# Eight more slots for the first batch of conditioning weights, in the space of the weight splits

**Profile.** One profiled execution on the slowest core, in us unless ns is written; L12 is line 12 of the kernel. 1 busy time (PEld: TensorE's weight loads), 2 busy tenths in 40 slices (PEclk: granted clock), 3 DMA queues, 4 the chain that ended last, 5 costly groups with the idle time before them and its releaser, 6 DMA issues.

```text
span 2453.7 us, 38201 instructions
## 1 busy us (share of the span) xinstructions
PE 2366.3 (96%) x15360; PEld 2050.1 (84%) x15360; DVE 1846.3 (75%) x2555; ACT 1144.3 (47%) x1613; POOL 296.4 (12%) x433
## 2 busy tenths in 40 slices
PE   5889999989999999999999999998999999999999
PEld 3578988888888888888887888888888888888888
DVE  2547875869999889888887685666999667766775
ACT  2333664355553455445544365535545345544553
POOL 3221321220101000110030121001010000000000
PEclk8899998999999999999999999999999999999999
DMA  9988786878989888998886876555897566656664
GB/s 309 339 287 276 254 269 221 283 236 251 299 283 319 281 258 262 295 299 256 258 271 216 270 247 217 178 170 180 251 299 228 192 189 189 190 191 190 190 191 147
DMA packets 450512, 596.90 MB, mean 243 GB/s; under 512 B 24172, under 2 KB 397984, under 8 KB 450080
## 3 DMA queue, kind: packets, MB, share of 16 engines
q1 hardware_dynamic: 394640, 392.47, 50.1%
q0 software_dynamic: 55296, 201.35, 25.4%
q10 hardware_dynamic: 400, 0.65, 0.1%
HBM read 592.30 MB, written 2.10 MB: 242 GB/s over the span
## 4 chain that ended last, share of the span: by engine, by line
PE 77%; DVE 12%; issue 4%; DMA 3%; ACT 3%; POOL 0%; ACTq 0%; DVEq 0%
PE bank L1096 77%; DVE wlo L1669 4%; DVE acc L1663 3%; DMA ada<-in_w_ada_dram 3%; ACT whi L1422 1%; DVE T L1688 1%; DMA rows<-in_b_ada_dram 0%; DVE yg L1695 0%; DVE yv L1695 0%; DVE r L1737 0%; DVE T L1752 0%; POOL ada L1065 0%; DVE yv L1696 0%; DVE mx L1705 0%; DVE yv L1701 0%
## 5 line engine op out<-in xcount | busy, mean ns | idle before, releaser
L1096 PE MATMUL bank<-hx,whi 128*128 128x512 f32 (+1 forms) x4480 | 1364.1, 364 | 5.4 <-ACT z L1422 2.8
L1669 DVE TENSOR_TENSOR wlo<-raw,whi 128x1024 fp32r<-128x1024 f32 (+2 forms) x774 | 908.0, 1178 | 457.3 <-ACT whi L1422 456.0
L1422 ACT ACTIVATE whi<-raw 128x1024 fp32r<-128x1024 f32 (+2 forms) x774 | 780.2, 1017 | 820.5 <-PE bank L1096 771.1
L1096 PE MATMUL bank<-hx,wlo 128*128 128x256 f32 x3840 | 1090.2, 284 | 28.8 <-DVE hx L1773 20.4
L1096 PEld LDWEIGHTS bank<-hx,whi 128*128 128x128 f32 x4480 | 804.5, 190 | 147.9 <-issue 10.7
L1096 PEld LDWEIGHTS bank<-hx,wlo 128*128 128x128 f32 x3840 | 733.4, 191 | 46.8 <-issue 21.7
L1096 PE MATMUL bank<-mx,whi 128*128 128x512 f32 (+1 forms) x2096 | 616.0, 358 | 0.6 <-DVE xT L1719 0.6
L1096 PE MATMUL bank<-mx,wlo 128*128 128x256 f32 x1728 | 488.7, 283 | 0.0
L1096 PEld LDWEIGHTS bank<-mx,whi 128*128 128x128 f32 x2096 | 373.4, 191 | 66.1 <-issue 8.9
L1065 POOL DMA_DIRECT2D ada<-in_w_ada_dram x384 | 237.2, 620 | 1483.1 <-DVE acc L1663 927.1
L1096 PEld LDWEIGHTS bank<-mx,wlo 128*128 128x128 f32 x1728 | 330.2, 191 | 1.8 <-issue 1.2
(11 more groups left out here) (163 smaller groups left out, 1269.7 us busy)
## 6 DMA issues: line engine op xcount, KB each, us to landing
ada<-in_w_ada_dram POOLq DMA_DIRECT2D x384, 512.0 KB, 5.9
raw<-in_ffn_w_up_dram SPq DMA_DIRECT2D x352, 512.0 KB, 4.6
raw<-in_ffn_w_down_dram SPq DMA_DIRECT2D x176, 512.0 KB, 4.3
raw<-in_w_in_dram SPq DMA_DIRECT2D x128, 512.0 KB, 5.0
raw<-in_w_out_dram SPq DMA_DIRECT2D x48, 512.0 KB, 4.2
raw<-in_w_out_dram SPq DMA_DIRECT2D x32, 256.0 KB, 4.0
raw<-in_mla_w_uq_dram SPq DMA_DIRECT2D x12, 384.0 KB, 4.8
raw<-in_mla_w_ukv_dram SPq DMA_DIRECT2D x6, 512.0 KB, 6.3
```

The costliest lines, as they stand in the source:

```text
L1096: return pe.matmul(out_, lhsT, rhs, start=start, stop=stop, skip_group_check=True)
L1422: return act.activation(out_, in_, ACT.Copy)
L1669: i_ = tt(dst, src, high.bitcast(F32), ALU.subtract)
```

**Old kernel.**

| | before |
|---|---|
| median of 3 runs | 2454.14 us (2452.26 to 2456.25) |
| profiled execution: time, span | 2455.87 us, 2453.7 us |
| TensorE matmul busy | 2366.3 us, 96% |
| VectorE busy | 1846.3 us, 75% |
| ScalarE busy | 1144.3 us, 47% |
| GpSimd busy | 296.4 us, 12% |
| DMA over the span | 596.90 MB, 243 GB/s |
| chain that ended last | PE 77%, DVE 12%, issue 4%, DMA 3%, ACT 3% |

**Task.**

```python
cond = jax.nn.silu(c)                                   # 1 x 2048
for l in range(L):                                      # L = 2
    mod = (cond @ w_ada[l] + b_ada[l])[:, None, :]      # w_ada[l]: 2048 x 12288
    sh1, sc1, g1, sh2, sc2, g2 = jnp.split(mod, 6, axis=-1)
    h = rms_norm(x) * (1.0 + sc1) + sh1
    z = h @ w_in[l]
    ...                                                 # three head groups side by side
    x = x + g1 * mix
    h = rms_norm(x) * (1.0 + sc2) + sh2
    x = x + g2 * conv_ffn(h, ffn_w_up[l], ffn_conv_w[l], ffn_conv_b[l], ffn_w_down[l])
```

**Patch.** During the first batch the eight slots of `whi` and `wlo` are also seen as one tile `first_ada` of eight part slots, so that its loads go round 13 slots instead of five; the last five parts of the batch lie in the old slots again, so that the second batch goes on with five. The loads of the whole first batch and of the first five parts of the second one stand at the beginning of the plan. Each load still waits until the part before it in its slot is used, and the first parts of the second batch still wait for weight loads. The sync engine begins its weight loads after 28 used parts instead of 30.

```diff
+FIRSTS = 2 * SPLITS
...
+def ada_slots():
+
+    slots = []
+    for m in range(32 * N_BATCH):
+        x = m % (ADAS + FIRSTS)
+        slots.append(ADAS + x if x < FIRSTS and m < 32 - ADAS else m % ADAS)
+    before, turn, last, count = [], [], {}, {}
+    for m, s_ in enumerate(slots):
+        before.append(last.get(s_))
+        count[s_] = count.get(s_, 0) + 1
+        turn.append(count[s_])
+        last[s_] = m
+    return slots, before, turn
...
         for q in range(4):
             m = 4 * self.ada_g + q + ADAS
-            if m < 4 * 8 * N_BATCH:
+            if 4 * 8 + ADAS <= m < 4 * 8 * N_BATCH:
                 self.add("ald", m)
...
-        for m in range(ADAS):
+        for m in range(4 * 8 + ADAS):
             self.add("ald", m)
...
+        first_ada, _ = place("first_ada", FIRSTS * 1024, offset=o_w)
...
-            sp.wait_ge(ada_used, 4 * 8 - 2)
+            sp.wait_ge(ada_used, 4 * 8 - 4)
...
-                    if m >= ADAS:
-
-                        if ("part", m - ADAS) in num:
-                            pool.wait_ge(ada_used, num["part", m - ADAS] + 1)
+                    if before is not None:
+
+                        if ("part", before) in num:
+                            pool.wait_ge(ada_used, num["part", before] + 1)
```

More of the change, by code:

```diff
@@ L105 @@
 PLACE = {g: x for x, g in enumerate(RING)}
+def ada_slots():
[10 more added lines that the diff above has]
+    return slots, before, turn
+ADA_SLOT, ADA_BEFORE, ADA_TURN = ada_slots()
 def part_at(m):
@@ L794, in bass_trunk @@
         raw, _ = place("raw", RAWS * UNIT)
-        whi, _ = place("whi", SPLITS * UNIT, F32R)
+        whi, o_w = place("whi", SPLITS * UNIT, F32R)
         wlo, _ = place("wlo", SPLITS * UNIT, F32R)
         ada, _ = place("ada", ADAS * 1024)
+        first_ada, _ = place("first_ada", FIRSTS * 1024, offset=o_w)
         xT, _ = place("xT", KC * S)
@@ L851, in ch, with ada_part @@
             return t[:, k * S:(k + n) * S]
+        def ada_part(m):
+            s_ = ADA_SLOT[m]
+            return ada[:, s_ * 1024:(s_ + 1) * 1024] if s_ < ADAS else first_ada[:, (s_ - ADAS) * 1024:(s_ - ADAS + 1) * 1024]
         def hi(t, k):
@@ L887, in bass_trunk @@
         w_loaded = [sem(f"w_loaded{i}") for i in range(RAWS)]
-        ada_loaded = [sem(f"ada_loaded{i}") for i in range(ADAS)]
+        ada_loaded = [sem(f"ada_loaded{i}") for i in range(ADAS + FIRSTS)]
         x_loaded, first_loaded, small_loaded, stored = (
@@ L1050, in _ @@
                     m = t[1]
-                    part, s_ = part_at(m), m % ADAS
+                    part, before = part_at(m), ADA_BEFORE[m]
                     l, groups = BATCHES[part // 32]
-                    if m >= ADAS:
-                        if ("part", m - ADAS) in num:
-                            pool.wait_ge(ada_used, num["part", m - ADAS] + 1)
+                    if before is not None:
+                        if ("part", before) in num:
+                            pool.wait_ge(ada_used, num["part", before] + 1)
                         else:
-                            pool.wait_ge(part_mixed, num["vpart", m - ADAS] + 1)
+                            pool.wait_ge(part_mixed, num["vpart", before] + 1)
                     if 32 <= m < 32 + ADAS:
@@ L1064, in _ @@
                         kt, width, c0, k0 = 1, 1024, groups[part // 16 % 2 * 4] * 256, part % 16
-                    pool.dma_start(ada[:, s_ * 1024:(s_ + 1) * 1024].rearrange("p (k n) -> p k n", k=kt),
+                    pool.dma_start(ada_part(m).rearrange("p (k n) -> p k n", k=kt),
                                    w_ada[l, k0 * P:(k0 + kt) * P, c0:c0 + width].rearrange("(k p) n -> p k n", p=P)
-                                   ).then_inc(ada_loaded[s_], 16)
+                                   ).then_inc(ada_loaded[ADA_SLOT[m]], 16)
                 elif t[0] == "bias":
@@ L1219, in _ @@
                         m = load_of(4 * g + q)
-                        s_ = m % ADAS
-                        pe.wait_ge(ada_loaded[s_], 16 * (m // ADAS + 1))
+                        part = ada_part(m)
+                        pe.wait_ge(ada_loaded[ADA_SLOT[m]], 16 * ADA_TURN[m])
                         for j in range(4):
@@ L1224, in _ @@
                             i_ = mm(B_ADA[32 * j:32 * j + 32, 0:256], condz[:, a:a + 32],
-                                    ada[:, s_ * 1024 + j * 256:s_ * 1024 + (j + 1) * 256], i == 0 and q == 0,
+                                    part[:, j * 256:(j + 1) * 256], i == 0 and q == 0,
                                     i == 7 and q == 3)
@@ L1649, in _ @@
                     m = t[1]
-                    n, s_, q = num["vpart", m], m % ADAS, part_at(m) % 16
-                    dve.wait_ge(ada_loaded[s_], 16 * (m // ADAS + 1))
+                    n, q = num["vpart", m], part_at(m) % 16
+                    dve.wait_ge(ada_loaded[ADA_SLOT[m]], 16 * ADA_TURN[m])
                     if n:
@@ L1657, in _ @@
                         dve.wait_ge(part_summed, n // 16)
-                    w_, c_ = ada[:, s_ * 1024:(s_ + 1) * 1024], sml[:, 32 + q:33 + q]
+                    w_, c_ = ada_part(m), sml[:, 32 + q:33 + q]
                     a_ = acc[:, 0:1024]
```

**Predicted.** Transfers were taken to bound the kernel until about 160 us, TensorE the rest. Recovered transfer time of 4.9 us plus 0.3 us for smaller shortfalls, nothing taken off, gave 2454.1 - 5.2 = 2448.9 us, between 2446.0 and 2453.0.

**Effect.** The kernel needs nearly the same time, 0.25% more.

The kernel became slower: 2459.09 us (median of 10 runs, 2458.14 to 2461.14) against 2453.07 us (10 runs beside them, 2449.06 to 2456.41). The ratio is 1.0025 with a 95% interval of 1.0017 to 1.0033, about 6 us.

A forecast was written before the change was run, and what follows sets the result against it.

The forecast's parts named there:

- the later schedule moves as a whole with its start: After the first batch: transfers stay full, the later schedule moves forward as a whole, and TensorE, bounding the rest, keeps the gain.
- transfers alone are the limit until about 160 us: From the start until about 160 us: the kernel is bound by its transfers, not by TensorE.
- the stretch that the prediction leaned on: From 110 to 120 us: DMA engines run full at 349 GB/s while TensorE works on whatever has landed.
- more slots fill the gaps left by TensorE's other work: First batch, 20 to 24 and 48 to 56 us: thirteen slots bridge stretches losing 1.2, 1.6 and 0.7 us.
- thirteen slots bridge the gaps and cost nothing there: First batch: thirteen slots bridge the first three gaps; no transfer or engine work is added, and nothing is taken off.
- The sum's 4.9 us of transfer time lost: Four stretches between 20 and 72 us below 349 GB/s: 1.2, 1.6, 0.7 and 1.4 us lost, together 4.9 us.
- TensorE may not use the parts fast enough between its other work: First batch: one of two things said to eat into the gain, given no size.
- The way to the other side that was named: Kernel start: eight more queued parts delay condition and bias rows, TensorE begins 6 us later, about 2457 us; slower chance 0.08.

**Why the prediction was wrong.**

The kernel was forecast to gain 5.2 us, to 2448.9 us, and lost 6 (2459.09 against 2453.07 us beside it). The main cause: the last load of small parameters landed 11.0 us after TensorE was ready to turn them, where the kernel before had no such wait. TensorE keeps its order, so it used no conditioning part from 46.7 to 61.8 us. The last five parts of the batch had to wait for the old slots, which held parts not yet used, although six of the thirteen slots stood empty; so the DMA engines fell to 33 and 0 GB/s between 56 and 64 us, and the first projection began at 83.22 instead of 76.59 us.

- That the later schedule moves as a whole with its start was right: a delay of 6.6 us at the first projection was 6.4 us at 360 us, and 6.0 us in the medians. That transfers alone are the limit until about 160 us is shown less well: TensorE waited 20.2 us for parts between 15 and 170 us in the kernel before, but from 110 to 120 us, the stretch that the prediction leaned on, it was busy for all of the 10 us as well.
- That more slots fill the gaps left by TensorE's other work was right in the early stretches: 338 GB/s for 245 from 20 to 24 us, 344 for 210 from 48 to 52 us.
- The step that failed is that thirteen slots bridge the gaps and cost nothing there, so that the sum took nothing off. It left out that TensorE also waits for small parameter loads, which the sync engine issues over the same DMA engines, and that these went through in the gaps: from 16 to 20 us the sync engine's queue moved 1039 packets with five slots and 316 with thirteen, and its last small packet ended at 38.3 us before and 57.8 us after. With thirteen slots the DMA engines were full until 52 us, and the last small load was issued at 48.3 us instead of about 32 us. The sum's 4.9 us of transfer time lost became 10.8 us, from 52 to 72 us; over the first 160 us the kernel moved 2.2 MB less than before, 6.4 us at the full rate, close to the measured loss of 6.0 us.
- The prediction did warn that TensorE may not use the parts fast enough between its other work. That is what happened in kind, but it was given no price, and its reason was a wait, not work.
- The way to the other side that was named, eight more parts holding back other loads, was the right kind and named the wrong load: the bias and condition rows landed at 13.47 us, as before (13.63 us). They are issued within the first 3 us; the loads that suffered come later in the sync engine's queue, the last at 32.4 us before. Its price of 3 us, for a start 6 us later and without a reason why only half of that would count, was half the loss.
- That late small loads are the cause was shown from both sides. With the first sixteen parts back on five slots, and all else as changed, the wait vanished and the kernel took 2453.36 us, ratio 1.0002 (0.9993 to 1.0010). With five slots and only that one load issued late, it took 2460.14 us, ratio 1.0033 (1.0022 to 1.0045). And with nine slots two executions of one kernel, on two chips, had waits of 1.4 and 7.6 us, began the first projection at 75.36 and 83.39 us, and stood 8.0 us apart at the spatial weights. The new tail (the last five parts of the batch back in the old slots) and the earlier weight loads are in the first of these kernels, which lost nothing, so they do not cost the 6 us by themselves; the tail is how the wait came to stop the transfers in the changed kernel.
- The gain itself was also put too high for what the slots allow. With the extra slots in use only from part 16 of the batch on, the stretch from 48 to 56 us was full (345 and 353 GB/s), but the last three parts lie in old slots that came free only after 58.8 us, the transfers fell to 256 and 282 GB/s from 60 to 68 us, and the batch ended at 70.27 us against 69.66. The largest gain seen is 2.4 us at the spatial weights, in the nine-slot execution with the short wait, and its whole time of 2454.06 us shows none of it.
- Moving the turning of the small parameters behind the next bursts took the wait away but not the loss (2458.87 us with 13 slots, 2458.58 us with five): the vector work behind it then holds the copy that the first modulation needs, for 7 us. With 13 slots all parts of the batch were then used by 67.6 us, against 69.3 us with the same move and five slots and 70.8 us in the kernel before: without the wait the change does bring the end of the batch forward, by 1.7 us here.

The Trainium skill, page "DMA: Bandwidth & Descriptors", section "Queues, rings and completion order", says that each DMA engine takes turns between the queues that have work, a packet at a time. The traces agree where both queues had work: with thirteen slots they moved 318 and 316 packets from 16 to 20 us, and 316 and 308 from 44 to 48 us. From 28 to 36 us the sync engine's queue moved fewer, 470 against 714, so by these counts the turns are not the whole of the delay; how much comes from the sync engine being held while issuing (8.32 us for one 32 KB load) was not taken apart. Nor was a kernel tried that has thirteen slots from the start, small loads that land early and a tail that keeps its depth.

**What to carry to other kernels.**

A deeper prefetch queue is not free for the other loads on the same DMA engines: before making one deeper, list every load that the in-order engine waits for while the queue is full, small ones above all, and where each is issued. Those loads may have depended on the gaps in which the queue ran dry, as the small loads did here. And when slots are added for a stretch, follow the slot order to its end: here the last five parts still hung on the five old slots, and a wait of TensorE stopped the transfers with six new slots empty.

**What the runs showed of the hardware.**

Two queues that both had work shared the DMA engines by packets and not by bytes: from 16 to 20 us, with thirteen slots, 318 packets with 1.16 MB of conditioning weights and 316 packets with 0.20 MB of small loads. When the conditioning queue ran dry, with five slots, the small loads moved 1039 packets in the same 4 us.

A 1 KB load in 256 pieces took 3.91 us from issue to landing where the DMA engines had just run half idle (share 0.50 from 48 to 52 us) and 10.04, 12.86 and 19.56 us beside a deep queue. In the execution of the changed kernel and in the slower one with nine slots it landed only as the conditioning transfers ran out (12% and 14% DMA share from 56 to 60 us); with the turning moved it landed at 61.4 us beside full transfers (344 GB/s from 60 to 64 us). The issue itself of a load was held up to 8.32 us, where the same kind took 0.43 to 1.74 us before.

The outcome at a middle depth was not steady: with nine slots the same kernel issued its last small load at 34.4 us in one execution and at 38.07 us in another on another chip, with waits of 1.4 and 7.6 us.

TensorE's clock fell during its 11 us wait, and its first work after it ran at the lower of the two levels: the granted clock was 0.75 from 48 to 52 us and 0.50, which is 1.2 GHz, from 52 to 60 us, with TensorE standing until 58.4 us. It was 1.00 from 64 to 68 us, after 4 us of full work, and 0.50 again from 72 us, behind stretches in which TensorE was busy for 1.88 and 1.31 of 4 us.
